# A layer's expert stage: scattered output rows in place of give-back matmuls, and a routing that runs into the first gather

## The chip, the core and the metric

The kernel runs on one core of a Trainium2 chip. The metric is the device time of one execution in microseconds (us); the runs shown are three executions, and their median is quoted. TensorE (PE), VectorE (DVE), ScalarE (ACT), GpSimd (POOL) and SyncE (SP) each run their own list of instructions and meet at semaphores.

## What is computed

One decoder layer for 256 prompt tokens and 64 sample tokens. The change touches its last part, the expert mixture, which the reference states as:

```python
def hier_moe(h, lp):
    x = h.reshape(Bn * T, D)
    g_logits = (x @ lp['router_group_w'] + lp['router_group_b']).astype(jnp.float32)
    g_star = jnp.argmax(g_logits, axis=-1)
    ...
    top_v, top_i = lax.top_k(e_logits, INNER_TOP_K)
    ...
    hid = jax.nn.silu(jnp.einsum('nd,edf->nef', x, lp['expert_w1'])) * jnp.einsum('nd,edf->nef', x, lp['expert_w3'])
    y = jnp.einsum('nef,efd->nd', hid * gate[:, :, None], lp['expert_w2'])
    return y.reshape(Bn, T, D)
...
    x = x + hier_moe(rms_norm(x, lp['norm_ffn']), lp)
```

A token takes one of 4 groups, and 2 of that group's 4 experts. D is 2048, an expert is 512 wide, all data are float32.

## The kernel before, in words

Two functions come last: `phase_route` (L2115) picks the experts, `phase_moe` (L2326) computes them. Between them stands a barrier of all engines.

**Routing.** PE turns the residual rows `x1` (L2163), DVE multiplies by the norm's gain (L2224), PE makes 20 logits a token (L2155, L2174). ACT writes the normed rows `h2` (L2195), and SP stores them to DRAM as `h2_rows` (L2148). DVE ranks group and expert logits with small linked instructions (L2246 to L2262), takes gates out of ACT's exponentials (L2265 to L2274), counts tokens (L2276, L2277), fills the plan of work (L2279 to L2300) and the place of each token (L2302 to L2319). PE's L2178 counts the tokens ahead of each one in its group, L2180 all of a group. ACT also makes the rounded upper part (`w_high`, L150) of the first four chunks of weights, which are in memory already.

**Items.** Tokens are worked on by item: up to 128 tokens of one group. This input gives 4 items. For each item DVE builds a 0/1 matrix `Dm` (L2557, `places`), PE multiplies it with the token numbers (L2410, `token_ids`), DVE casts them (L2575), and POOL gathers the 128 rows by an indirect DMA from `h2_rows` (L2375, behind a one-element instruction L2374) into `X`. PE turns `X` (L2417); ACT and DVE split it into two parts with the gain (L2520, L2564). This is done for item 0 ahead of the loop and for the next item inside it: places at chunk 14 and 15 (`PLACES_AT`), turns and splits at chunks 41 to 46.

**Chunks.** An item has 48 chunks of weights of 1 MB, in the order w1, w3, w2 of its experts. SP loads a chunk into a ring of 4 buffers (L2034) when DVE is done with the chunk four before (`w_low`); ACT makes the upper part when PE has used the slot four before; DVE makes the lower part (L154); PE runs 12 matmuls of 512 columns (L159 to L161). ACT and DVE are three chunks ahead of PE (`AHEAD`).

**Giving back.** At the end of an item the output is in `ex_Y`. ACT and DVE split it into two parts (L2613 and the line above), and in the next item's chunks 1 to 13 (`BACK_AT`), twelve times, PE puts two matmuls with the turned `DT` into bank B (`give_back`, L2423, L2424) and DVE adds 128 or 64 rows of 512 to `x1` (L2571). In item 0 these add zeros, from buffers that POOL clears (L2365 to L2367). `DT` comes from three transposes at chunk 14 (L2462) and a DVE cast (L2597). Behind the last item the twelve run once more by themselves (L2506, L2617), and SP stores `x1` (L2400).

**Order of the start.** DVE does `places(0)`, `take_ids(0)`, the four lower parts of the first chunks, then the splits of X; each lower part lets SP load one chunk.

Of the kernel before, what the change touches and what calls it, by code (L numbers as in the profile page):

```python
# [60 lines left out]
def constants():  # L61
# [33 lines left out]
    c["token_id"] = (p[:, None] + P * np.arange(3)[None, :]).astype(f)  # L95
# [2019 lines left out]
def phase_route(nc, m, io):  # L2115


    with ExitStack() as ctx:
        sb = lambda n, sh: ctx.enter_context(nc.sbuf_tensor(n, sh, F32))
        h2T, rw, rb = sb("rt_h2T", [P, KT, T]), sb("rt_w", [P, KT, 32]), m.rt_b  # L2120
        fold2, fold = sb("rt_fold2", [P, 64]), sb("rt_fold", [P, 32])
        tot, rms, rstd, part = sb("ffn_sum", [P, 3]), sb("ffn_rms", [P, 3]), sb("ffn_rstd", [P, 3]), sb("rt_part", [P, T])
        lg, le = sb("rt_lg", [P, 3, 4]), sb("rt_le", [P, 12, 4])
        c1, c2 = sb("rt_c1", [P, 12, 4, 4]), sb("rt_c2", [P, 12, 4, 4])
        rk, oh, sel = sb("rt_rank", [P, 12, 4]), sb("rt_onehot", [P, 3, 4]), sb("rt_sel", [P, 12, 4])
        mg, eg, gs, gp = sb("rt_mg", [P, 3]), sb("rt_eg", [P, 3, 4]), sb("rt_gs", [P, 3]), sb("rt_gp", [P, 3])
        me, ex, es, gt = sb("rt_me", [P, 12]), sb("rt_ex", [P, 12, 4]), sb("rt_es", [P, 12]), sb("rt_gate", [P, 12, 4])
        pos, cnt, nt, start, nx = sb("rt_pos", [P, 3, 4]), sb("rt_cnt", [P, 4]), sb("rt_nt", [P, 4]), sb("rt_start", [P, 4]), sb("rt_nx", [P, 4])
        actv, wst, w_t, w_g = sb("rt_active", [P, ITEMS, 4]), sb("rt_wst", [P, ITEMS, 4]), sb("rt_wtile", [P, ITEMS]), sb("rt_wgroup", [P, ITEMS])
        big = sb("rt_big", [P, 3, ITEMS, 4])  # L2130
        has, plan = sb("rt_has", [P, 3, ITEMS]), sb("rt_plan", [1, 8])
        tps = ctx.enter_context(nc.psum_tensor("rt_tps", [P, 2, 512], F32))
        lps = ctx.enter_context(nc.psum_tensor("rt_lps", [P, 3, 512], F32))
        pps = ctx.enter_context(nc.psum_tensor("rt_pps", [P, 64], F32))
        kps = ctx.enter_context(nc.psum_tensor("rt_kps", [P, 512], F32))
# [14 lines left out]
        def _(pe):  # L2150
            def logits_of(k0):

                pe.wait_ge(stored, 3 * (k0 // 4) + 3)
                for j in range(4):
                    mm = pe.matmul(kps[32 * j:32 * j + 32, :T], rw[:, k0 + j, :], h2T[:, k0 + j, :], start=(k0 == 0), stop=(k0 == KT - 4))  # L2155
                return mm

            for n, (t, k0) in enumerate(jobs):
# [3 lines left out]
                for j in range(4):  # L2162
                    mm = pe.transpose(tps[:, n % 2, j * P:j * P + r], m.x1[:r, t, (k0 + j) * P:(k0 + j + 1) * P], m.const("ident")[:r, :r])  # L2163
# [12 lines left out]
            for t in range(3):  # L2176
                for t2 in range(t + 1):
                    pe.matmul(pps[:, 4 * t:4 * t + 4], m.const("before" if t2 == t else "ones"), oh[:, t2, :], start=(t2 == 0), stop=(t2 == t))  # L2178
            for t in range(3):
                mm = pe.matmul(pps[:, 12:16], m.const("ones"), oh[:, t, :], start=(t == 0), stop=(t == 2))  # L2180
            mm.then_inc(counted, 1)

        @block.scalar
        def _(act):
            def split(n):
                act.wait_ge(m.ex_landed[n], 16)
                split_high(act.copy, m.high[n][:], m.ring[n][:]).then_inc(m.ex_high, 1)
# [595 lines left out]
```

## Time and profile before

| what | us |
|---|---|
| runs (median, lowest, highest of 3) | 1849.82, 1848.37, 1851.28 |
| profiled execution, span | 1848.2 |
| PE busy, DVE busy, ACT busy, POOL busy | 1548.8, 1154.3, 831.7, 255.0 |
| from the end of the layer's output projection to the first expert matmul | 1171.7 to 1229.7 |
| first expert matmul to the last give-back | 1229.7 to 1843 |

Times of rows are counted from the span's start. "Chunk 4 of item 0" starts with its first L159. Matmul records are longer than the distance to the next one, as they are pipelined, so the distance from start to start is read. PEclk is the granted TensorE clock: 1.00 is 2.4 GHz, 0.50 is 1.2 GHz.

### The profile page before, as it was taken

What the parts mean: (1) busy time and instruction counts of PE and PEld (TensorE: products, weight loads), DVE (VectorE), ACT (ScalarE), POOL (GpSimd) and SP (SyncE); (2) the same over time, 40 slices, a digit from 0 to 9 for tenths busy, and PEclk for the clock granted to TensorE, in tenths of its full rate; (3) what the DMA queues carried; (4) which work ended last, traced back from release to release, by engine and by line L of the source; (5) the groups of instructions that cost most, each with busy time, mean ns of one, the idle gap of its engine ahead of it and who ended that gap; (6) DMA issues with size and microseconds to landing.
All of it is one profiled execution on the core that took longest, in us unless ns stands there. A gap on an engine that the chain in (4) does not pass through costs nothing. (4 is left out here: it accounts for less than half of the span.)

```text
span 1848.2 us, 28212 instructions
## 1 busy us (share of the span) xinstructions
PE 1548.8 (84%) x9312; PEld 1224.3 (66%) x9312; DVE 1154.3 (62%) x1673; ACT 831.7 (45%) x1079; POOL 255.0 (14%) x350
## 2 busy tenths in 40 slices
PE   3899999989968988877414599759999999999997
PEld 2799998555547765554302477547887787788786
DVE  4243342564323656656797734467899789889788
ACT  4132231343424634433202423435776677677575
POOL 0100002443110025654420000010000000000000
PEclk9999999999965769989657699869999999999999
DMA  5844458999633548996100563149999999999996
GB/s 161 227 145 132 144 143 147 176 160 150 91 80 62 212 85 187 212 206 166 22 0 4 160 228 127 66 153 324 354 358 319 336 367 325 346 376 331 324 366 251
DMA packets 325268, 370.73 MB, mean 201 GB/s; under 512 B 193829, under 2 KB 227906, under 8 KB 314834
## 3 DMA queue, kind: packets, MB, share of 16 engines
q1 hardware_dynamic: 309506, 326.66, 58.4%
q0 software_dynamic: 14544, 43.01, 10.3%
q8 instruction: 31, 0.51, 0.1%
q10 hardware_dynamic: 1152, 0.26, 0.1%
q14 instruction: 35, 0.29, 0.1%
HBM read 361.79 MB, written 19.47 MB: 206 GB/s over the span
## 5 line engine op out<-in xcount | busy, mean ns | idle before, releaser
L154 DVE TENSOR_TENSOR w_low<-w_raw,w_high 128x2048 fp32r<-128x2048 f32 x212 | 484.7, 2290 | 115.6 <-ACT w_high L150 115.0
L150 ACT CAST w_high<-w_raw 128x2048 fp32r<-128x2048 f32 x212 | 405.3, 1916 | 196.0 <-PE ex_A L161 98.0
L159 PE MATMUL ex_A<-w_high,ex_XT_high 128*128 128x512 f32 x512 | 204.5, 399 | 0.0
L160 PE MATMUL ex_A<-w_low,ex_XT_high 128*128 128x512 f32 x512 | 203.0, 397 | 0.0
L161 PE MATMUL ex_A<-w_high,ex_XT 128*128 128x512 f32 x512 | 202.8, 396 | 0.0
L159 PE MATMUL proj_acc<-w_in_high,hT_high 128*128 128x296 f32 x448 | 135.2, 302 | 14.0 <-DVE w_in_low L154 14.0
L450 POOL DMA_DIRECT2D cmp_pages<-in_cache_kv_cmp x128 | 87.6, 688 | 384.1 <-issue 384.1
L160 PE MATMUL proj_acc<-w_in_low,hT_high 128*128 128x296 f32 x448 | 135.1, 302 | 0.0
L161 PE MATMUL proj_acc<-w_in_high,hT_low 128*128 128x296 f32 x448 | 134.8, 301 | 0.0
L573 PE MATMUL cmp_zps<-cmp_xT,cmp_w1s 128*128 128x512 f32 (+1 forms) x288 | 119.4, 570 | 10.3 <-DVE cmp_xT L627 6.7
L154 DVE TENSOR_TENSOR w_in_low<-w_in_slot,w_in_high 128x1184 fp32r<-128x1184 f32 x56 | 76.5, 1390 | 80.2 <-ACT w_in_high L150 80.2
L159 PEld LDWEIGHTS ex_A<-w_high,ex_XT_high 128*128 128x128 f32 x512 | 97.3, 190 | 22.8
L161 PEld LDWEIGHTS ex_A<-w_high,ex_XT 128*128 128x128 f32 x512 | 97.1, 190 | 22.8
L160 PEld LDWEIGHTS ex_A<-w_low,ex_XT_high 128*128 128x128 f32 x512 | 97.1, 190 | 22.2
L159 PE MATMUL ex_Y<-w_high,ex_hT_high 128*128 128x512 f32 x256 | 105.9, 414 | 0.0
L150 ACT CAST w_in_high<-w_in_slot 128x1184 fp32r<-128x1184 f32 x56 | 64.9, 1185 | 85.7 <-PE proj_acc L341 58.5
L160 PE MATMUL ex_Y<-w_low,ex_hT_high 128*128 128x512 f32 x256 | 102.9, 402 | 0.0
L161 PE MATMUL ex_Y<-w_high,ex_hT 128*128 128x512 f32 x256 | 102.8, 402 | 0.0
L573 PEld LDWEIGHTS cmp_zps<-cmp_xT,cmp_w1s 128*128 128x128 f32 x288 | 52.9, 198 | 68.8 <-issue 53.8
L159 PEld LDWEIGHTS proj_acc<-w_in_high,hT_high 128*128 128x128 f32 x448 | 85.4, 191 | 14.5 <-DVE w_in_low L154 14.4
L160 PEld LDWEIGHTS proj_acc<-w_in_low,hT_high 128*128 128x128 f32 x448 | 85.5, 191 | 0.0
L161 PEld LDWEIGHTS proj_acc<-w_in_high,hT_low 128*128 128x128 f32 x448 | 85.4, 191 | 0.0
(526 smaller groups left out, 2819.4 us busy)
## 6 DMA issues: line engine op xcount, KB each, us to landing
w_raw<-in_expert_w SPq DMA_DIRECT2D x196, 1024.0 KB, 5.3
w_in_slot<-in_w_in SPq DMA_DIRECT2D x56, 592.0 KB, 4.9
cmp_pages<-in_cache_kv_cmp POOLq DMA_DIRECT2D x128, 128.0 KB, 7.7
cmp_pages<-in_cache_kv_cmp SPq DMA_DIRECT2D x128, 128.0 KB, 6.6
w_raw<-in_w_out SPq DMA_DIRECT2D x16, 1024.0 KB, 7.0
sel_k_rows<-in_cache_kv_sel POOLq DMA_DIRECT2D x64, 128.0 KB
sel_k_rows<-in_cache_kv_sel SPq DMA_DIRECT2D x64, 128.0 KB, 3.7
sel_v_rows<-in_cache_kv_sel SPq DMA_DIRECT2D x64, 128.0 KB, 3.6
```

The lines of the kernel that those rows point to most:

```text
L150: return copy(high.bitcast(F32R), x)
L154: return dve.tensor_tensor(low.bitcast(F32R), x, high, ALU.subtract)
L159: pe.matmul(out, r(a_high), r(b_high), start=start, stop=False)
L160: pe.matmul(out, r(a_high), r(b_low), start=False, stop=False)
L161: return pe.matmul(out, r(a_low), r(b_high), start=False, stop=stop)
L450: eng.dma_start(view(m.cmp_pages[u][(j % 2) * 64:(j % 2) * 64 + 64, j // 2, r2 * HD:], (P, 8), (1, HD)), page[r2]).then_inc(m.cmp_pages_in ...
L573: mm = pe.matmul(view(zps[:, kv, :], (q.hb, NKV), (16, q.tiles), (1, 16)), m.w1[:, kv, rp, :], mov, start=(rp == 0), stop=(rp == 7))
```

## The change

It does the following:

1. The two phases become one; no barrier stands between them, and banks and buffers are shared.
2. `h2_rows` holds the raw `x1`, stored at once. ACT no longer writes normed rows; the norm's factor goes into the gates (`gate5`, a fifth column) and into the scale of the Silu.
3. DVE's order: group logits and their ranks, then the expert logits, then the places of item 0 straight out of PE's counts (`first_places`), the ids, and then the plan. Then it waits for the first quarter of X (`x_made`), does the first lower part, the splits of X, the second lower part, the expert ranks and gates, lower parts 3 and 4, and the slots.
4. PE takes the gates at chunk 1 and not ahead of chunk 0.
5. No give-back: ACT copies X to `Xres` at chunk 2; at the end of the item DVE adds `Xres` to `ex_Y` into `ysb`; POOL scatters `ysb` by two indirect DMAs straight to the outputs, rows of the other output being out of bounds and left out. DVE makes the row numbers at chunk 8 (`SENT_BY`), behind a wait for the scatter before (`rows_free`). The DT transposes, POOL's clearing, the final twelve give-backs and SP's stores go.

POOL, new:

```diff
+            pool.tensor_tensor(fold[:], fold2[:, :32], fold2[:, 32:], ALU.add).then_inc(folded, 1)
+            pool.sem_inc(paused, 1)
+            pool.sem_inc(rows_free, 1)
+            pool.wait_ge(m.h2_out, 48)
+
+            def fetch(w, at):
+                pool.wait_ge(id_ready, w + 1)
+                pool.wait_ge(paused, at)
+                pool.tensor_tensor(pause[:], eps[:1], eps[:1], ALU.mult).then_inc(paused, 1)
+                pool.indirect_dma_start(out=X, out_offset=None, in_=io["h2_rows"],
+                                        in_offset=bass.IndirectOffsetOnAxis(ap=idx[:, :1], axis=0)).then_inc(x_in, 16)
+
+            fetch(0, 1)
+            items = count(pool)
+            with pool.Fori(0, items) as w:
+                pool.wait_ge(x_made, w * 4 + 4)
+                pool.wait_ge(res_ready, w + 1)
+                fetch(w + 1, w * 2 + 2)
+                pool.wait_ge(rows_ready, w + 1)
+                pool.wait_ge(y_added, w * 4 + 8)
+                pool.wait_ge(paused, w * 2 + 3)
+                pool.tensor_tensor(pause[:], eps[:1], eps[:1], ALU.mult).then_inc(paused, 1)
+                for out, rows, at in ((io["y_prompt"], SEQ, to_prompt), (io["y_sample"], NTS, to_sample)):
+                    pool.indirect_dma_start(out=dram(out, 0, (D, rows), (1, D)), out_offset=bass.IndirectOffsetOnAxis(ap=at[:, :1], axis=0),
+                                            in_=view(ysb[:], (1, D)), in_offset=None, bounds_check=rows - 1, oob_is_err=False).then_inc(y_sent, 16)
+                pool.wait_ge(y_sent, w * 32 + 32)
+                pool.sem_inc(rows_free, 1)
```

SP:

```diff
             for t in range(3):
-                sp.wait_ge(scaled, t + 1)
-                sp.dma_start(dram(io["h2_rows"], t * P * D, (D, ROWS[t]), (1, D)), m.h2[:ROWS[t], t, :]).then_inc(m.h2_out, 16)
+                sp.dma_start(dram(io["h2_rows"], t * P * D, (D, ROWS[t]), (1, D)), m.x1[:ROWS[t], t, :]).then_inc(m.h2_out, 16)
+            sp.sem_inc(w_low, RING)
...
+            with sp.Fori(0, count(sp)) as w:
+                load(w, w, range(RING, CHUNKS))
+                load(w, w + 1, range(CHUNKS, CHUNKS + RING))
```

PE:

```diff
-            def give_back(n, bank):
...
+            pe.wait_ge(id_ready, 1)
             pe.wait_ge(x_in, 16)
             for q in range(4):
-                if q == 3:
-                    pe.wait_ge(id_ready, 1)
                 turn_x(q)
...
                 pe.wait_ge(x_low, w * 4 + 4)
-                for t in range(3):
-                    mm = pe.matmul(B[:, 1, :NE], Dm[:ROWS[t], t, :], m.gate4[:ROWS[t], t, :], start=(t == 0), stop=(t == 2))
-                mm.then_inc(g_made, 1)
...
                         if e == 0:
-                            pe.wait_ge(y_low, w * 4 + 4)
+                            pe.wait_ge(y_added, w * 4 + 4)
...
-                        if n in BACK_AT:
-                            u = BACK_AT[n]
...
-                            give_back(u, B[:, u % 2, :]).then_inc(back, 1)
-                        if n == PLACES_AT:
-                            pe.wait_ge(added, w * 12 + 12)
+                        if n == 1:
+                            pe.wait_ge(rt.gates_ready, 1)
                             for t in range(3):
-                                mm = pe.transpose(B[:, 0, t * P:t * P + ROWS[t]], Dm[:ROWS[t], t, :], I[:ROWS[t], :ROWS[t]])
-                            mm.then_inc(D_turned, 1)
+                                mm = pe.matmul(B[:, 1, :NE + 1], Dm[:ROWS[t], t, :], m.gate5[:ROWS[t], t, :], start=(t == 0), stop=(t == 2))
+                            mm.then_inc(g_made, 1)
                         if n == PLACES_AT + 1:
+                            pe.wait_ge(g_ready, w + 1)
                             pe.wait_ge(D_ready, w + 2)
                             token_ids()
```

ACT:

```diff
+            def split_first(n):
+                act.wait_ge(landed[n], 16)
+                split_high(act.copy, high[n][:], ring[n][:]).then_inc(w_high, 1)
...
+            split_first(0)
+            split_first(1)
+            split_first(2)
+            act.wait_ge(sub_done, 1)
+            act.activation(rt.eg[:], rt.eg[:], ACT.Exp)
+            act.activation(rt.ex[:], rt.ex[:], ACT.Exp).then_inc(rt.exps, 1)
+            split_first(3)
...
+                    if n == 2:
+                        act.wait_ge(y_added, w * 4 + 4)
+                        act.copy(Xres, X).then_inc(res_ready, 1)
...
-                        act.activation(s1[:], A[:, 0, :], ACT.Silu).then_inc(silu, 1)
+                        else:
+                            act.wait_ge(g_ready, w + 1)
+                        act.activation(s1[:], A[:, 0, :], ACT.Silu, scale=gsl[:, NE:NE + 1]).then_inc(silu, 1)
...
-                act.wait_ge(free, used("w2", NE - 1, w))
-                for c in range(4):
-                    split_high(act.copy, yh[:, c, :], Y[:, c, :]).then_inc(y_high, 1)
```

DVE (the routing's arithmetic, cut into `route_plan`, `route_slots` and `route_gates`, is left out: its instructions stay, with two more in the gates):

```diff
                 dve.wait_ge(id_made, w + 1)
-                dve.tensor_copy(idx[:], B[:, 1, 508:509]).then_inc(id_ready, 1)
-
-            places(0)
-            dve.sem_inc(y_low, 4)
+                dve.tensor_copy(idv[:], B[:, 1, 508:509])
+                dve.tensor_scalar(idx[:], B[:, 1, 508:509], -1.0, 0.0, ALU.add, ALU.max).then_inc(id_ready, 1)
+
+            first_places()
+            dve.wait_ge(counted, 1)
+            v.mark(dve.tensor_copy(rt.pos[:], view(pps, (4, 3), (1, 4))))
+            v.link(dve.tensor_copy(rt.cnt[:], cps))
             take_ids(0)
-            for n in range(RING):
-                split(0, n)
+            dve.sem_inc(y_added, 4)
+            route_plan(dve, v, m, rt)
+            dve.wait_ge(x_made, 1)
+            split(0, 0)
             for q in range(4):
                 split_x(0, q)
+            split(0, 1)
+            rank(le[:], 12, rk[:])
+            v.link(ts(rt.sel[:], rk[:], 1.5, None, ALU.is_lt))
+            route_gates(dve, v, m, rt)
+            split(0, 2)
+            split(0, 3)
+            route_slots(dve, v, m, rt)
             with dve.Fori(0, count(dve)) as w:
-                dve.wait_ge(g_made, w + 1)
-                dve.tensor_copy(gsl[:], B[:, 1, :NE]).then_inc(g_ready, 1)
                 for n in range(CHUNKS):
-                    if n in BACK_AT:
-                        u = BACK_AT[n]
-                        dve.wait_ge(back, w * 12 + (u + 1))
-                        add_back(u, B[:, u % 2, :], added)
+                    if n == 1:
+                        dve.wait_ge(g_made, w + 1)
+                        dve.tensor_copy(gsl[:], B[:, 1, :NE + 1]).then_inc(g_ready, 1)
                     if n + AHEAD >= RING:
                         split(w, n + AHEAD)
                     mat, e = order[n // 4]
+                    if n == SENT_BY:
+                        dve.wait_ge(rows_free, w + 1)
+                        dve.wait_ge(id_ready, w + 1)
+                        dve.tensor_scalar(off[:, 0:1], idv[:], 0.5, 1e6, ALU.is_lt, ALU.mult).then_inc(slot_ready, 1)
+                        dve.tensor_scalar(off[:, 1:2], idv[:], SEQ + 0.5, 1e6, ALU.is_lt, ALU.mult).then_inc(slot_ready, 1)
+                        dve.wait_ge(slot_ready, w * 3 + 3)
+                        dve.scalar_tensor_tensor(out=to_prompt[:], in0=idv[:], scalar=-1.0, in1=off[:, 0:1], op0=ALU.add, op1=ALU.add)
+                        dve.scalar_tensor_tensor(out=to_sample[:], in0=idv[:], scalar=-1.0 - SEQ, in1=off[:, 1:2], op0=ALU.add, op1=ALU.add).then_inc(rows_ready, 1)
                     if n == PLACES_AT:
-                        dve.wait_ge(D_turned, w + 1)
...
-                        places(w + 1)
+                        dve.tensor_copy(sl[:], view(m.slot[:, 0, bass.ds(w + 1, 1)], (SLOTS, 3))).then_inc(slot_ready, 1)
+                        dve.wait_ge(slot_ready, w * 3 + 4)
+                        mark_places()
...
+                dve.wait_ge(free, used("w2", NE - 1, w))
+                dve.wait_ge(res_ready, w + 1)
                 for c in range(4):
-                    dve.wait_ge(y_high, w * 4 + (c + 1))
-                    split_low(dve, ysb[:, c, :], Y[:, c, :], yh[:, c, :]).then_inc(y_low, 1)
+                    dve.tensor_tensor(ysb[:, c, :], Y[:, c, :], Xres[:, c * 512:(c + 1) * 512], ALU.add).then_inc(y_added, 1)
                 split(w, CHUNKS + AHEAD)
-            for n in range(12):
-                dve.wait_ge(last_back, n + 1)
-                add_back(n, (A if n % 4 < 2 else B)[:, n % 2, :], last_added)
```

DVE around the first gather, from the places of item 0 on (`ex_token` are the row numbers, `w_low` the lower parts); before:

```order
L2554 COPY ex_slot<-token_slots 128x3
L2557 TENSOR_SCALAR ex_D<-cpack,ex_slot 128x128 x3
L2575 CAST ex_token<-ex_B 128x1
L154 TENSOR_TENSOR w_low0<-w_raw0,w_high0 128x2048
L154 TENSOR_TENSOR w_low1<-w_raw1,w_high1 128x2048
L154 TENSOR_TENSOR w_low2<-w_raw2,w_high2 128x2048
L154 TENSOR_TENSOR w_low3<-w_raw3,w_high3 128x2048
L2564 SCALAR_TENSOR_TENSOR ex_XT<-ex_A,feat,ex_XT_high 128x128 x8
L2564 SCALAR_TENSOR_TENSOR ex_XT<-ex_B,feat,ex_XT_high 128x128 x8
```

and now, from the end of the plan on (the ids stand ahead of the plan):

```order
L2140 CAST work_plan<-rt_plan 1x8
L154 TENSOR_TENSOR w_low0<-w_raw0,w_high0 128x2048
L2540 SCALAR_TENSOR_TENSOR ex_XT<-ex_A,feat,ex_XT_high 128x128 x8
L2540 SCALAR_TENSOR_TENSOR ex_XT<-ex_B,feat,ex_XT_high 128x128 x8
L154 TENSOR_TENSOR w_low1<-w_raw1,w_high1 128x2048
L2502 TENSOR_TENSOR rt_c1<-rt_le 128x192
```

The lower parts of chunks 1 to 4 stood between the ids and the splits of X; one now stands there, behind the plan.

PE at chunk 0's last matmuls and chunk 1's first in the loop; before:

```order
L159 MATMUL ex_A<-w_high,ex_XT_high 128x512
L160 MATMUL ex_A<-w_low,ex_XT_high 128x512
L161 MATMUL ex_A<-w_high,ex_XT 128x512
L2423 MATMUL ex_B<-ex_y_high,ex_DT 128x512
L2424 MATMUL ex_B<-ex_y,ex_DT 128x512
L2488 REGISTER_ALU
L159 MATMUL ex_A<-w_high,ex_XT_high 128x512
L160 MATMUL ex_A<-w_low,ex_XT_high 128x512
L161 MATMUL ex_A<-w_high,ex_XT 128x512
```

and now:

```order
L159 MATMUL ex_A<-w_high,ex_XT_high 128x512
L160 MATMUL ex_A<-w_low,ex_XT_high 128x512
L161 MATMUL ex_A<-w_high,ex_XT 128x512
L2381 MATMUL ex_B<-token_gates,ex_D 128x5 x3
L2405 REGISTER_ALU
L159 MATMUL ex_A<-w_high,ex_XT_high 128x512
L160 MATMUL ex_A<-w_low,ex_XT_high 128x512
L161 MATMUL ex_A<-w_high,ex_XT 128x512
```

The two give-back matmuls have gone and the gates' matmul stands in their place.

POOL ahead of its loop, before:

```order
L2365 MEMSET ex_DT 128x384
L2366 MEMSET ex_y_high 128x2048
L2367 MEMSET ex_y 128x2048
L2374 TENSOR_TENSOR ex_pause<-eps 1x1
L2375 DMA proj<-h_rows,ex_token 128x2048
L2361 TENSOR_LOAD work_plan
```

and inside its loop now:

```order
L2272 ISA
L2273 TENSOR_TENSOR ex_pause<-eps 1x1
L2274 DMA proj<-h_rows,ex_token 128x2048
L2284 REGISTER_ALU
L2285 REGISTER_ALU
L2286 TENSOR_TENSOR ex_pause<-eps 1x1
L2288 DMA y_prompt<-ex_y,ex_prompt_row 256x2048
L2288 DMA y_sample<-ex_y,ex_sample_row 64x2048
```

The clearing is gone; behind the gather of the next item come two scatters.

## Rows read from the trace of the kernel before

**Rows 1.** Windows in the loop: length, busy times (instructions), PEclk, DMA share, GB/s

```profile
1445.00:1505.00 60.00, 60.00 (x264) 48.60 (x263) 50.48 (x25) 42.73 (x26) 0.00 (x0) 1.00 0.98 358
...
1750.00:1810.00 60.00, 60.00 (x266) 48.66 (x265) 51.42 (x27) 42.61 (x26) 0.00 (x0) 1.00 1.00 371
```

**Rows 2.** Timeline 1190 to 1230 us, all engines: start, duration, engine, line, tile

```profile
1190.94 2.38 PE L2178 MATMUL rt_pps<-rt_onehot,cpack 128*128 128x4 f32 x12 [2.61 <-DVE rt_onehot L2254]
...
1203.79 3.67 DVE L2557 TENSOR_SCALAR ex_D<-cpack,ex_slot 128x128 f32<-128x128 f32 x3
...
1207.52 1.52 PE L2410 MATMUL ex_B<-cpack,ex_D 128*128 128x1 f32 x6 [12.92 <-DVE ex_D L2557]
...
1209.15 8.89 DVE L154 TENSOR_TENSOR w_low<-w_raw,w_high 128x2048 fp32r<-128x2048 f32 x4
...
1209.38 2.11 POOL L2374 TENSOR_TENSOR ex_pause<-eps 1x1 f32<-1x1 f32 x1 [1.99 <-issue]
...
1211.65 2.94 POOL L2375 DMA_INDIRECT proj<-h_rows,ex_token  x1 [0.17 <-issue]
...
1223.05 2.18 ACT L2520 ACTIVATE ex_XT_high<-ex_A,feat 128x128 fp32r<-128x128 f32 x8 [25.18 <-PE ex_A L2417]
...
1224.23 2.16 DVE L2564 SCALAR_TENSOR_TENSOR ex_XT<-ex_A,feat,ex_XT_high 128x128 fp32r<-128x128 f32 x8 [6.19 <-ACT ex_XT_high L2520]
...
1228.52 1.23 PE L2437 MATMUL ex_B<-token_gates,ex_D 128*128 128x4 f32 x6 [2.95 <-DVE ex_XT L2564]
```

**Rows 3.** Windows: the routing's gates, its slots, chunk 0 of item 0; columns as rows 1

```profile
1194.30:1196.20 1.90, 0.30 (x2) 0.21 (x1) 1.61 (x11) 1.90 (x2) 0.00 (x0) 0.50 0.00 0
...
1200.10:1202.80 2.70, 0.00 (x0) 0.00 (x0) 2.32 (x15) 0.00 (x0) 0.00 (x0) 0.50 0.00 0
...
1229.70:1234.80 5.10, 5.10 (x13) 4.04 (x13) 0.16 (x1) 0.00 (x0) 0.00 (x0) 0.50 0.00 0
```

**Rows 4.** The gathers of rows by their line: duration ns min/median/max, landing

```profile
DMA to landing us min/median/max: 7.2/7.3/10.2
```

**Rows 5.** DMA issues 1123 to 1140 us: count, size, median us from issue to landing

```profile
w_raw<-in_expert_w SPq DMA_DIRECT2D x2, 1024.0 KB, 5.5
```

**Rows 6.** Timeline of POOL at the gather for item 3

```profile
1587.36 0.97 POOL L2375 DMA_INDIRECT proj<-h_rows,ex_token  x1
```

**Rows 7.** Timeline of PE: first matmuls of four chunks (4 of item 0; 19, 20 of item 1; 0 of item 2)

```profile
1245.50 0.39 PE L159 MATMUL ex_A<-w_high,ex_XT_high 128*128 128x512 f32 x1
...
1448.90 0.39 PE L159 MATMUL ex_A<-w_high,ex_XT_high 128*128 128x512 f32 x1
...
1451.69 0.40 PE L159 MATMUL ex_A<-w_high,ex_XT_high 128*128 128x512 f32 x1
...
1533.42 0.50 PE L159 MATMUL ex_A<-w_high,ex_XT_high 128*128 128x512 f32 x1
```

**Rows 8.** Window at chunk 15 of item 0

```profile
1280.00:1290.00 10.00, 7.85 (x25) 6.05 (x24) 5.29 (x8) 2.14 (x2) 1.17 (x2) 0.68 0.91 334
```

**Rows 9.** Timeline of ACT, then DVE, then PE, around chunk 15 of item 2

```profile
1579.24 1.91 ACT L150 CAST w_high<-w_raw 128x2048 fp32r<-128x2048 f32 x1 [1.21 <-PE ex_Y L161]
...
1583.40 0.49 DVE L2597 CAST ex_DT<-ex_B 128x320 fp32r<-128x320 f32 x1
...
1586.79 0.15 DVE L2575 CAST ex_token<-ex_B 128x1 int32<-128x1 f32 x1
...
1584.73 0.92 PE L2410 MATMUL ex_B<-cpack,ex_D 128*128 128x1 f32 x6 [2.15 <-DVE ex_D L2557]
...
1585.57 0.50 PE L159 MATMUL ex_Y<-w_high,ex_hT_high 128*128 128x512 f32 x1
```

**Rows 10.** Waits in the loop, 1230 to 1832 us: total us, times, longest

```profile
ACT w_high L150 <- DMA w_raw<-in_expert_w: 3.0, 3, 1.4
```

**Rows 11.** Timeline of DVE behind the last item

```profile
1831.50 2.48 DVE L154 TENSOR_TENSOR ex_y<-ex_Y,ex_y_high 128x512 fp32r<-128x512 f32 x4
...
1833.95 2.29 DVE L154 TENSOR_TENSOR w_low<-w_raw,w_high 128x2048 fp32r<-128x2048 f32 x1
```

More of the change, by code:

```diff
@@ new lines, in route_slots @@
+def route_slots(dve, v, m, rt):
+    tt, ts, red = dve.tensor_tensor, dve.tensor_scalar, dve.tensor_reduce
+    big, actv, oh, pos, has, w_t = rt.big, rt.actv, rt.oh, rt.pos, rt.has, rt.w_t
+    v.link(tt(pos[:], pos[:], oh[:], ALU.mult))
+    slot = view(m.slot[:], (SLOTS, 3), (1, ITEMS))
+    for t in range(3):
+        v.mark(tt(big[:, t], view(actv[:, 0, :], (4, ITEMS), (1, 4)), view(pos[:, t, :], (0, ITEMS), (1, 4)), ALU.mult))
+    v.wait()
+    v.mark(dve.memset(m.slot[:], -1.0))
+    v.wait()
+    v.link(red(slot, big[:], AX_X, ALU.add))
+    for t in range(3):
+        v.mark(tt(big[:, t], view(actv[:, 0, :], (4, ITEMS), (1, 4)), view(oh[:, t, :], (0, ITEMS), (1, 4)), ALU.mult))
+    v.wait()
+    v.link(red(has[:], big[:], AX_X, ALU.add))
+    v.link(ts(w_t[:], w_t[:], float(P), None, ALU.mult))
+    v.link(tt(slot, slot, view(w_t[:], (0, 3), (1, ITEMS)), ALU.subtract))
+    v.link(ts(slot, slot, 1.0, None, ALU.add))
+    v.link(tt(slot, slot, has[:], ALU.mult))
+    v.link(ts(slot, slot, -1.0, None, ALU.add))
@@ L2129, in phase_route @@
[L2129 to L2135, printed above, removed]
+        rk, rt.oh, rt.sel = sb("rt_rank", [P, 12, 4]), sb("rt_onehot", [P, 3, 4]), sb("rt_sel", [P, 12, 4])
@@ new lines, in phase_moe @@
+        rt.big = sb("rt_big", [P, 3, ITEMS, 4])
+        rt.has, rt.plan = sb("rt_has", [P, 3, ITEMS]), sb("rt_plan", [1, 8])
+        ring, high, low = m.ring, m.high, m.low
+        Dm = sb("ex_D", [P, 3, P])
+        with nc.sbuf_tensor("rt_h2T", [P, KT, T], F32) as h2T:
+            pass
+        XT, XTh, hT = sb("ex_XT", [P, KT, P]), sb("ex_XT_high", [P, KT, P]), sb("ex_hT", [P, 2, 4, P])
+        sl, gsl = sb("ex_slot", [P, 3]), sb("ex_gate", [P, NE + 1])
+        s1, hid, hTh = sb("ex_silu", [P, 512]), sb("ex_hid", [P, 512]), sb("ex_hT_high", [P, 2, 4, P])
@@ L2547, in _ @@
         def _(dve):
+            v = Chain(dve, v_step)
+            tt, ts, red = dve.tensor_tensor, dve.tensor_scalar, dve.tensor_reduce
+            v.mark(dve.memset(lg[:], 0.0))
+            v.link(dve.memset(le[:], 0.0))
+            for n, (t, k0) in enumerate(jobs):
+                r = ROWS[t]
+                dve.wait_ge(turned, n + 1)
+                tt(h2T[:, k0:k0 + 4, t * P:t * P + r], view(tps[:, n % 2, :], (P, 4), (1, r)), view(m.feat[:, g0 + k0:], (1, 4), (0, r)), ALU.mult).then_inc(stored, 1)
+                if n == 5:
+                    dve.wait_ge(summed, 1)
+                    red(tot[:], m.ffn_ssq[:], AX_X, ALU.add).then_inc(totalled, 1)
+                if n == 8:
+                    dve.wait_ge(rooted, 1)
+                    v.link(dve.reciprocal(rt.rstd[:], rms[:]))
```

382 lines of the change are left out of this document (140 added, 242 removed).

## The prediction

> **What bounds the kernel now.** I read the windows of the loop first. In sixty microseconds PE is busy for sixty, at the full clock, DVE for 49 to 51, ACT for 43, and the DMA engines show a share of 0.98 to 1.00 at 358 to 371 GB/s [rows 1]. PE sets the pace there and the transfers are close behind. The waits agree: in the whole loop ACT waited for loads 3 times, 3.0 us in all [rows 10]. From chunk 19 to chunk 20 of an item is 2.79 us for 12 matmuls [rows 7], so a matmul costs 0.2325 us. Chunks 1 to 13 have 14 matmuls each.
>
> Then the places of the next item. In item 2, ACT and DVE each finish a weight chunk ahead of them (ACT 1579.24 + 1.91, then DVE until the cast at 1583.40), `ex_DT` is cast, `ex_D` is made, and PE has waited 2.15 us when it can take the ids [rows 9]. In item 0 the granted clock falls to 0.68 on the mean of the ten us around it [rows 8].
>
> Last the start, where PE has no weights to work on. PE begins the counts at 1190.94, `ex_D` stands only at 1207.5 (its three instructions took 3.67 us beside POOL's clearing), the ids leave PE at 1209.04, and POOL's one-element instruction takes 2.11 us beside the four lower parts (1209.15 to 1218.04). The gather is issued at 1211.65 in 2.94 us [rows 2] and lands 10.2 us after its start [rows 4], at 1221.85. XT and the gates follow, and chunk 0 starts when the gates' matmul ends, at 1228.52 + 1.23 = 1229.75 [rows 2].
>
> **The start, step by step.** PE's first counts end at 1190.94 + 2.38 = 1193.32 [rows 2]. Between them and the ids now stand some four linked instructions for the slot and three for D. Eleven such in the gates took 1.90 us, 0.17 each [rows 3], and slot and D inside an item 0.84 us, from the end of the cast at 1583.89 to PE's 1584.73 [rows 9]; POOL clears nothing any more, so I take this price and not the 3.67. D is there at about 1194.6, ids leave PE 1.52 us later at 1196.1 and DVE at about 1196.4. From the end of the ids (1586.94) to the gather's issue is 0.42 us inside an item [rows 6, 9]: the issue is at 1196.9. `h2_rows` must be stored by then; it is stored straight from `x1`, without ACT's norm, and I count no wait. DVE has only the plan's small instructions beside the gather, so the issue takes 0.97 us [rows 6] and not 2.94.
>
> The landing is unknown in this setting. Above stands the 10.2 us that it took, below the 5.5 us of a load of the same 1 MB with little beside it [rows 4, 5], perhaps 5.0. Four loads start beside it in the kernel before, and none now (SP waits for lower parts, which come later), so I take 6.0, near the lone load, under the 7.2 of the gathers inside items. It lands at 1202.9. The Trainium skill (DMA: Bandwidth & Descriptors, Anatomy of one DMA — SWDGE (gpsimd) path) fits a GpSimd DMA as 2.0 us plus bytes by 436 GB/s; for 1 MB that gives 4.4 us, an estimate, and a sum 1.6 us lower. No gather in this trace came near it, so the sum stays with the rows.
>
> From the landing to X's first quarter split by ACT were 1.2 us. DVE then does one lower part (2.29 [rows 11]), and needs 4.3 us for the 16 splits (1224.23 to the gates' matmul, 1228.52 [rows 2]): 1202.9 + 1.2 + 2.3 + 4.3 gives 1210.7, and chunk 0 at about **1211**. SP, which waits for lower parts, sends the load of chunk 4 at about 1206.5, that of chunk 5 at 1213 and two more at 1219 and 1221.5, where the first four left between 1211.4 and 1218 before. Each lands 5.5 us later [rows 5], and the last is needed for the lower part of chunk 7 at about 1231: covered, by 4 us, which is what a later third or fourth lower part would use up.
>
> Chunk 0 runs at the low clock for 5.1 us as before [rows 3], to 1216. DVE meanwhile owes the second lower part (2.3), expert ranks (2.1, a dozen linked instructions), gates (1.9 [rows 3], two more instructions): they stand at 1217, PE stalls 1 us there and spends 1.23 on them. Two lower parts (4.4), slots (2.7 [rows 3]), the loop's entry (0.9, an estimate) and the lower part of chunk 4 (2.3) end at 1227.3. PE's side is 1218.2 + 3 × 2.79 = 1226.6, and more if the clock rises late. I take chunk 4 at 1228.0, against 1245.50 [rows 7]: **−17.5**.
>
> **Inside the items.** A removed pair costs 2 × 0.2325 = 0.465 us. Item 0 has eight left from chunk 4 on (−3.7), and the transposes before the places go (−0.5): **−4.2**. In items 1 to 3 chunk 0 to chunk 15 takes 52.15 us in item 2 [rows 7, 9]. Without pairs and transposes it is 15 × 2.79 = 41.9, the gates' matmul 0.75 at full clock, ids 0.84 and a stall for `ex_D`. The chain that ends that stall (ACT behind PE's chunk, DVE, D) is shorter only by the cast's 0.49 and PE arrives earlier by as much, so the stall goes on: 2.5. The sum is 46.0, and 0.4 for turns of the loop makes 46.4: 5.75 less. Ahead of chunk 0 the gates' 0.75 go, so each item gives −6.5, three **−19.5**.
>
> Small things have cover. DVE loses 48 adds and gets a few small instructions; ACT gets a copy and loses the split of Y; both have 9 us of idle time in sixty [rows 1]. If that were gone, a copy of the size of a cast (1.91 [rows 9]) would show in each item, some 6 us. The scatter adds some 0.65 MB an item to 49 MB of transfers: 2 us of DMA an item, hidden under PE's stalls at the places; up to 6 if not.
>
> **The end.** DVE's last splits of Y end at 1831.50 + 2.48 = 1834.0 [rows 11]; the adds take their place. One last lower part follows (1833.95, 2.29 [rows 11]). POOL's one-element instruction meets it as the first one met the lower parts (2.11 us, done as the first of four ended), so I count 1836.3 and two issues of 0.97. The second is given at about 1837.8 and lands 6 us later: end 1844.0 against the span's 1848.2, **−4.2**; −6.3 if it meets nothing and lands in 5, 0 if it lands in 10.
>
> **Sum.** −17.5 − 4.2 − 19.5 − 4.2 = −45.4, so 1802.8 for a span of 1848.2. The span stands 1.6 below the median of the runs: I forecast **1804**, faster by 2.5%.
>
> **Rivals.** *Transfers become the bound.* PE would ask for 1.05 MB every 2.79 us, 376 GB/s, in every chunk, where chunks 1 to 13 now leave room. For: shares of 0.98 to 1.00 [rows 1]. Against: PE, not the loads, paced those windows, with 3.0 us of waiting [rows 10]. An item moves 48 chunks, a gather and a scatter, 52 MB; at the 358 GB/s of the slower window [rows 1] 145.3 us. Two items, from chunk 0 of item 2 at 1533.42 [rows 7] to DVE's work behind item 3 at 1831.50 [rows 11], take 149.0 each, 142.5 with my change; so three items lose 2.8 each, 8.4 us: about **1812.5**. The Trainium skill (DMA: Bandwidth & Descriptors, Where 436 GB/s comes from) says that between HBM and SBUF about 358 GB/s a core binds, which would give this same time. The trace has a window of sixty us at 371 GB/s [rows 1], over that figure, so I don't take it as a wall.
>
> *The start gives part back.* The gather lands in 10.2 us all the same [rows 4], or the clock stays at 1.2 GHz through chunks 1 to 3, since PE has a stall behind chunk 0. The first is 4.2 us, the second 3 × 2.3 = 6.9 less what DVE's chain takes anyway: 1809 to **1811**.
>
> *Slower: the scatter's completion holds up DVE.* At chunk 8 DVE waits for `rows_free`, which POOL gives when both scatters of the item before have landed; behind it on DVE stand all lower parts, and behind those SP's loads and PE. Between the adds and that place lie eight chunks, 22 to 23 us, and I estimate 4 us more that DVE is ahead of PE (one chunk and a half). If the two scatters take S us from the adds to their landing, three items lose S − 27 each, and the end S − 10. The gathers land in 7.2 to 10.2 us [rows 4], which makes an estimate of 12 to 19 for both and costs the items nothing. The balance with the 45.4 gained is at S = 34; with S = 38, 3 × 11 + 28 = 61 gives **1865**. That wants scatters at a third of the gathers' speed or less, and nothing in the trace looks so.
>
> *The change does not do what it says*: DVE's wait for X does come ahead of its first lower part and chunks 1 to 13 do lose their pairs in the lists of instructions, so I give this no chance of its own.
>
> **How the numbers follow.** Forecast 0.70, transfers 0.15, the start 0.10, slower 0.03, none of these 0.02. Where forecast and rivals hold 1802 to 1813, the unknown landing (1 us below, 4 above), the low clock (1 either way), the stall at the places (its 2.5 gone altogether, 4 times: 10 less) and cover gone or both milder rivals together (6 to 7 above 1812.5) widen it: **1794 to 1819**. A measurement of this kernel tells about 0.2%, 3.7 us, from no change. Faster 0.96: all but the slow rival and 0.01; same 0.01; slower 0.03.
>
> **What would show it.** The gather issued at about 1197 in 1 us and landed at 1203; chunk 0 at 1211 and chunk 4 at 1228. Twelve matmuls and 2.79 us a chunk in chunks 1 to 13. PE waiting about 2.5 us for `ex_D` once an item. ACT waiting for loads a few us in all; if it is tens, the transfers bind. DVE not waiting at chunk 8, and the scatters landed in 6 to 10 us. Behind the last chunk some 14 us to the end. I am wrong if chunk 0 starts after 1216, if an item stays above 145 us, or if DVE's wait at chunk 8 shows at all.

## The result: 1.6% faster, just above the range

The changed kernel took 1819.06 us (median of 4 runs, 1815.97 to 1821.09) against 1849.25 (4 runs): 0.9841 of the time before, interval 0.9815 to 0.9868. Its profiled execution has a span of 1815.7. On another chip the pair gave 1814.41 and 1845.37 (0.9822, 0.9796 to 0.9847).

What comes ahead of the expert stage differs between profiled executions by up to six us, though its code is the same. So all stages here are counted from the last matmul of the output projection, which is at 1171.25 before and at 1171.02 now: 676.9 us to the end of the span before, **644.7** now. By the prediction's sum it would have been 1802.8 − 1171.25 = 631.5: that sum is 13.2 too low.

The start and the end came nearly as forecast. Timeline of the changed kernel: start, duration, engine, line, tile; in brackets how long the engine had waited, and for what.

```profile
1196.20 1.09 POOL L2274 DMA_INDIRECT proj<-h_rows,ex_token  x1 [0.56 <-issue]
...
1202.60 1.94 PE L2358 MATMUL ex_A<-cpack,proj 128*128 128x128 f32 x8 [7.62 <-DMA proj<-h_rows,ex_token]
...
1203.72 2.29 DVE L154 TENSOR_TENSOR w_low<-w_raw,w_high 128x2048 fp32r<-128x2048 f32 x1 [4.76 <-PE ex_A L2358]
...
1210.28 0.79 PE L159 MATMUL ex_A<-w_high,ex_XT_high 128*128 128x512 f32 x1 [4.04 <-DVE ex_XT L2540]
...
1226.90 0.50 PE L159 MATMUL ex_A<-w_high,ex_XT_high 128*128 128x512 f32 x1 [1.07 <-DVE w_low L154]
...
1804.56 2.48 DVE L2602 TENSOR_TENSOR ex_y<-ex_Y,proj 128x512 f32<-128x512 f32 x4
...
1807.21 2.08 POOL L2286 TENSOR_TENSOR ex_pause<-eps 1x1 f32<-1x1 f32 x1 [99.45 <-DVE ex_y L2602]
...
1809.44 1.00 POOL L2288 DMA_INDIRECT y_prompt<-ex_y,ex_prompt_row  x1 [0.16 <-issue]
```

The gather is issued in 1.1 us and not 2.94, PE has X 6.4 us after that issue began, chunk 0 starts at 1210.28 (forecast 1211) and chunk 4 at 1226.90 (forecast 1228); these answer to [rows 2, 7]. Behind the last item POOL's small instruction takes 2.08 us and ends with DVE's lower part (1809.24), as [rows 11] let expect, and the end comes 12.5 us behind the last chunk (forecast 14).

The miss lies inside the items. Waits from 1200 to 1830 us: total us, times, longest.

```profile
ACT w_high L150 <- DMA w_raw<-in_expert_w: 47.1, 43, 3.2
...
PE ex_B L2351 <- DVE ex_D L2526: 10.0, 4, 2.8
...
PE ex_Y L159 <- DVE ex_hT L154: 5.1, 4, 1.4
```

ACT waited for loads 43 times where [rows 10] has 3. Windows of the changed kernel: item 2; chunks 8 to 15 of it; chunk 15 alone (columns as in rows 1).

```profile
1509.75:1656.54 146.79, 142.85 (x621) 114.98 (x620) 121.80 (x88) 104.53 (x75) 8.24 (x5) 0.98 0.99 359
1532.99:1563.84 30.85, 26.91 (x107) 21.25 (x106) 24.58 (x22) 18.27 (x11) 1.18 (x2) 0.89 1.02 382
1558.87:1563.84 4.97, 4.97 (x13) 3.92 (x13) 1.01 (x3) 0.00 (x0) 1.18 (x2) 0.54 1.03 355
```

The DMA engines have hardly any rest in the item (share 0.99 over the whole of it), and chunk 15 runs at a mean clock of 0.54. PE's stop ahead of it, for the places of the next item, and the chain of the weights that makes PE wait at chunk 12 (PE, ACT and DVE):

```profile
1557.42 1.52 PE L2351 MATMUL ex_B<-cpack,ex_D 128*128 128x1 f32 x6 [2.76 <-DVE ex_D L2526]
...
1558.87 0.80 PE L159 MATMUL ex_Y<-w_high,ex_hT_high 128*128 128x512 f32 x1
...
1545.98 0.50 PE L159 MATMUL ex_Y<-w_high,ex_hT_high 128*128 128x512 f32 x1 [1.19 <-DVE ex_hT L154]
...
1541.01 1.91 ACT L150 CAST w_high<-w_raw 128x2048 fp32r<-128x2048 f32 x1 [0.63 <-DMA w_raw<-in_expert_w]
1542.83 0.57 ACT L150 CAST ex_hT_high<-ex_B 128x512 fp32r<-128x512 f32 x1
...
1545.17 0.68 DVE L154 TENSOR_TENSOR ex_hT<-ex_B,ex_hT_high 128x512 fp32r<-128x512 f32 x1
```

ACT waits for a load at 1541.01, so the turned hid behind it is late, and PE loses 1.2 us at chunk 12.

The table gives stretches of PE's chunks from first matmul to first matmul, of single profiled executions (the last item to the end of its last matmul); the numbers of all kernels stand together, since the experiments are read by them. How far single executions of one kernel lie apart can be read from two pairs: the changed kernel and experiment 9 differ by 0.1 us in the last column, experiments 4 and 10 by 3.6, and single stretches by up to 1.8.

| kernel | chunk 0 | chunk 4 | item 2: chunks 8 to 11 | 14 to 17 | 22 to 25 | items 1, 2, 3 | projection to end |
|---|---|---|---|---|---|---|---|
| before | 58.4 | 74.3 | 12.95 | 14.48 | 11.15 | 150.9, 147.7, 148.9 | 676.9 |
| changed | 39.3 | 55.9 | 12.99 | 17.77 | 11.33 | 147.0, 146.8, 146.6 | 644.7 |
| 1 late ids | 39.5 | 56.4 | 13.62 | 12.08 | 12.38 | 141.9, 142.8, 140.8 | 628.4 |
| 2 padded | 39.3 | 56.6 | 13.04 | 16.17 | 11.32 | 147.9, 149.5, 149.7 | 651.1 |
| 3 no scatter | 39.3 | 55.9 | 12.95 | 14.92 | 11.27 | 144.0, 144.3, 146.3 | 633.1 |
| 4 beside | 41.7 | 56.4 | 13.70 | 17.67 | 11.27 | 146.4, 147.4, 146.9 | 644.5 |
| 5 early places | 39.3 | 55.9 | 13.63 | 12.04 | 12.89 | 142.9, 143.3, 145.2 | 632.1 |
| 6 late turn | 39.6 | 56.6 | 12.01 | 12.08 | 16.65 | 141.3, 145.3, 140.3 | 629.9 |
| 7 before, late ids | 57.7 | 72.4 | 12.96 | 12.04 | 11.26 | 145.7, 145.5, 144.9 | 658.4 |
| 8 half loads | 39.3 | 55.9 | 11.64 | 16.18 | 11.27 | 143.7, 143.7, 143.8 | 631.5 |
| 9 changed again | 39.4 | 56.0 | 13.57 | 17.15 | 11.33 | 146.9, 146.8, 147.0 | 644.8 |
| 10 beside again | 41.7 | 56.5 | 13.76 | 16.50 | 11.33 | 145.2, 146.3, 146.0 | 640.9 |
| 11 late, beside | 41.6 | 56.5 | 13.68 | 12.08 | 12.66 | 140.5, 143.1, 144.5 | 629.9 |
| 12 half, late | 39.3 | 55.9 | 11.64 | 12.08 | 11.27 | 139.6, 139.6, 139.7 | 615.0 |

Chunk 0 and chunk 4 are those of item 0, from the projection's last matmul. The last column, from there to the end of the span, is called the stage below.

### The profile page after: what moved, and what is told of

Its sections match the earlier page's. It is cut to its first block and busy times, and to the rows that moved or that the text cites. A ratio compares the mean times of both kernels' runs of the same rounds, so it can differ in the third digit from the quotient of the medians.

```text
span 1815.7 us, 27838 instructions
## 1 busy us (share of the span) xinstructions
PE 1519.5 (84%) x9180; PEld 1198.5 (66%) x9180; DVE 1115.4 (61%) x1633; ACT 824.2 (45%) x1064; POOL 273.1 (15%) x359
## 5 line engine op out<-in xcount | busy, mean ns | idle before, releaser
L159 PE MATMUL proj_acc<-w_in_high,hT_high 128*128 128x296 f32 x448 | 135.8, 303 | 15.4 <-DVE w_in_low L154 15.4
```

The source lines that it names most:

```text
L159: pe.matmul(out, r(a_high), r(b_high), start=start, stop=False)
```

## The experiments

All edits are to the changed kernel, except in the seventh.

**1. Late ids.** PE takes the next item's ids at chunk 17.

```diff
+IDS_AT = 17
-                        if n == PLACES_AT + 1:
+                        if n == IDS_AT:
                             pe.wait_ge(g_ready, w + 1)
                             pe.wait_ge(D_ready, w + 2)
                             token_ids()
...
-                    if n == PLACES_AT + 1:
+                    if n == IDS_AT:
                         take_ids(w + 1)
```

> PE takes the ids of the next item at chunk 17 and not at chunk 15; the places are made where they were. Theory S (PE's stop for the places, and the low clock behind it, are a loss by themselves): chunks 14 and 15 take 5.6 us together in place of 10.9 to 12.2, the ids 0.8 at chunk 17, so each item gives 4.5 to 5.5 us: 1799 us (1796 to 1802). Theory L (the loads can't come faster from chunk 8 on): most of it comes back as PE or ACT waiting for weights in chunks 14 to 22; each item gives 1 to 3 us: 1807 to 1815.

Measured: 1803.62 us, 0.9774 of before (0.9726 to 0.9822); stage 628.4. The time lies between the two forecasts. Chunks 14 to 17 take 12.08 in all four items, as theory S has it; but part of theory L shows at once, as the wait and the window of item 2 tell:

```profile
ACT w_high L150 <- DMA w_raw<-in_expert_w: 115.2, 117, 2.8
```

```profile
1503.66:1646.46 142.80, 140.38 (x622) 112.78 (x621) 121.48 (x88) 104.46 (x75) 8.56 (x5) 1.00 1.00 367
```

Chunks 8 to 11 stay long, and chunks 22 to 25 now wait: 15.1 us in item 0, 12.4 in item 2. Over the four items chunks 14 to 17 gain 21.2 us, and 5.3 of them are lost again in chunks 22 to 25.

**2. Padded.** Two idle matmuls come back in chunks 1 to 11.

```diff
                         pe.wait_ge(w_low, w * CHUNKS + (RING + n + 1))
+                        if n == 1:
+                            pe.wait_ge(y_added, w * 4 + 4)
+                        if n in (1, 2, 3, 4, 5, 6, 7, 8, 9, 10, 11):
+                            for j in range(2):
+                                pe.matmul(Y[:, j, :], XTh[:, j, :].bitcast(F32R), high[n % RING][:, j, :].bitcast(F32R), start=True, stop=True)
```

> The changed kernel, with two idle matmuls of 512 columns in each of chunks 1 to 11 (11 pairs, 5.1 us of PE an item), where the kernel before had its give-back: no adds, no transposes. Theory S: PE's time in these chunks is the item's time, so 4 x 5.1 = 20 us more: 1839. Theory L (loads pace chunks 8 to 17, what PE saves it waits for later): chunks 1 to 7 grow by 3.3 us an item, but the waits at chunks 9, 11 and 14 shrink by 2 to 4 us: 1823 to 1830.

Measured: 1826.28 us, 0.9884 (0.9865 to 0.9904); stage 651.1, 6.4 us more than the changed kernel for 20.5 us of work on PE. Theory L. In items 1 to 3 chunks 0 to 7 take 4.35 us more: eight pairs, and 0.6 us of a wait that the padding itself brings, since its matmuls write `ex_Y` and DVE must have read it first. Chunks 8 to 11 take 13.04 with three pairs in them (1.4 us); without pairs and waits they take 11.64 (experiment 8), so no wait is left there. Some two thirds of the pairs' cost come back, as waits at chunks 8 to 11 that are gone and as shorter chunks 14 to 17 (16.17 and 14.61 us, where the changed kernel has 16.5 to 17.8), which hold the stop and the low clock.

**3. No scatter.**

```diff
-                for out, rows, at in ((io["y_prompt"], SEQ, to_prompt), (io["y_sample"], NTS, to_sample)):
-                    pool.indirect_dma_start(...)
-                pool.wait_ge(y_sent, w * 32 + 32)
```

> The scatters are left out, so nothing of the expert stage's output is written. The end loses 5 to 6 us in any case. If the scatters' 0.65 MB and their packets are what makes loads 8 to 11 late (landing 9 to 10 us): these land in 5 to 7 us, chunks 8 to 11 of items 1 to 3 take 11.6 to 12 us and not 12.8 to 14.5, 1805 us or less. If PE's faster pace alone makes them late: chunks 8 to 11 stay at 13 us, as in item 0, which has no scatter beside it: 1810 to 1813.

Measured: 1805.63 us in one run, between the two forecasts; stage 633.1, 11.6 less, of which 5.7 at the end (6.9 us behind the last chunk and not 12.5). Chunks 8 to 11 take 11.76, 12.95 and 12.45 in items 1 to 3, against 14.47, 12.99 and 12.82; experiment 9, the changed kernel again, has 13.00, 13.57 and 12.52. Neither line came out whole: item 1 loses its wait, items 2 and 3 keep most of it, and in item 2 chunk 15 is at the full clock (2.9 us and not 5.0), which the edit need not have brought. The loads tell more: the three that leave some 9 to 15 us into items 1 to 3, where the scatters run, land in 8.1 to 11.1 us in the changed kernel, in 5.9 to 8.5 without scatters and in 5.1 to 5.4 in the kernel before. So the scatters add to the wait, and are not the whole of its cause.

**4 and 10. Lower parts beside the gather.** The ordering of the start is undone.

```diff
             take_ids(0)
             dve.sem_inc(y_added, 4)
+            for n in range(RING):
+                split(0, n)
             route_plan(dve, v, m, rt)
-            dve.wait_ge(x_made, 1)
-            split(0, 0)
             for q in range(4):
                 split_x(0, q)
-            split(0, 1)
...
             route_gates(dve, v, m, rt)
-            split(0, 2)
-            split(0, 3)
```

> DVE does the first four lower parts right behind the ids, beside the first gather, as the kernel before, all else as changed. Forecast by the rows: POOL's small instruction 2.1 us and the issue 3 us beside the lower parts, landing 7 to 10 us with four loads beside it, chunk 0 at 1213 to 1217 in place of 1210.3; but DVE then owes less ahead of chunk 4, so chunk 4 at 1228 to 1231 in place of 1226.9: 1 to 4 us slower. Rival: the ordering is worth nothing, because DVE's work is only moved behind: chunk 4 within 1 us of 1226.9, the same time.

> Lower parts beside the first gather once more, timed more often. If the ordering is worth nothing: the same ratio as the changed kernel within 0.2%, since chunk 4 of item 0 starts at the same distance from the output projection within 0.6 us. If chunk 0, which was 2.4 us later, sets the time: 2 us or 0.13% slower than the changed kernel.

> The changed kernel as it is, to stand beside the next run: 0.984 of the kernel before (0.981 to 0.987), 643 to 647 us from the output projection to the end.

Measured: 0.9815 (0.9789 to 0.984) alone; side by side on one chip 0.9816 (0.9786 to 0.9847), the changed kernel 0.9822 (0.9796 to 0.9847). No difference that the runs can tell, so the rival's line and not the forecast of 1 to 4 us. POOL in experiment 4:

```profile
1192.90 2.15 POOL L2273 TENSOR_TENSOR ex_pause<-eps 1x1 f32<-1x1 f32 x1 [19.48 <-DVE ex_token L2547]
...
1195.22 2.95 POOL L2274 DMA_INDIRECT proj<-h_rows,ex_token  x1 [0.17 <-issue]
```

The small instruction takes 2.15 us and the issue 2.95 beside the lower parts, as in [rows 2], and chunk 0 starts 2.4 us later (41.7 and 39.3). But chunk 4 starts at 56.4 and 55.9: with the lower parts done early DVE owes less between them, and PE has no wait at chunk 4. The 4 us at the stage's end in experiment 10 are not from the start; in it the clock did not fall in item 1 (chunks 14 to 17 in 14.84).

**5. Early places.**

```diff
+MARK_AT = 12
-                    if n == PLACES_AT:
+                    if n == MARK_AT:
                         dve.tensor_copy(sl[:], view(m.slot[:, 0, bass.ds(w + 1, 1)], (SLOTS, 3))).then_inc(slot_ready, 1)
```

> DVE makes the places at chunk 12 and not at 14; PE takes the ids at chunk 15 as before, and need not stop for them. If the stop is what lets the clock fall: ids 0.8 us, chunk 15 at 2.8, chunks 14 to 17 in 12.1 us as with the late ids, from the end of the output projection to the end 628 us (624 to 632) where the changed kernel has 644.7 and the late ids 628.4. If the ids' six small matmuls let it fall: chunk 15 stays at 4.5 to 5.3, chunks 14 to 17 in 14 to 14.7, 636 to 639 us.

Measured: 1805.97 us, 0.9752 (0.9713 to 0.9791); stage 632.1, at the upper end of what was expected. The ids, at chunk 15:

```profile
1547.01 0.81 PE L2352 MATMUL ex_B<-cpack,ex_D 128*128 128x1 f32 x6
```

No wait, 0.81 us, chunks 14 to 17 in 12.04 in every item. So the stop, and not the small matmuls, is what precedes the low clock. It does not always bring it: chunk 15 took 2.88 to 2.89 us behind a stop of 2.15 in item 2 of the kernel before, of 2.3 in item 1 of experiment 2, of 2.6 in item 2 of experiment 3 and of 2.5 in item 1 of experiment 10.

**6. Late turn.** Experiment 1, and at chunk 10 ACT and DVE take the turned hid first.

```diff
-                    if n + AHEAD >= RING:
+                    if n + AHEAD >= RING and n != 10:
                         split(w, n + AHEAD)
...
                     if n in turn_at:
...
+                    if n == 10:
+                        split(w, n + AHEAD)
```

> Ids at chunk 17 as in the late ids, and ACT and DVE take the turned hid of the first expert ahead of the weights of chunk 13, not behind them. If PE's 1.2 to 1.6 us at chunk 12 are a matter of that order: chunk 11 takes 2.9 us and not 4.4, 1.3 us less an item, 623 us from the output projection to the end against 628.4. If the loads pace that stretch, the 1.3 us come back as waits for weights in chunks 12 to 26: 627 to 630.

Measured: 1801.66 us, 0.9724 (0.9682 to 0.9765); stage 629.9. Chunk 11 takes 2.80 in every item, and what that saves comes back at chunks 22 to 25: 13.0 and 16.7 us in items 1 and 2 against 11.6 and 12.4. The loads pace that stretch.

**7. The kernel before with late ids.** The edit of experiment 1 in the kernel before.

> The kernel before, with the ids taken at chunk 17. If the stop and the clock were a loss there too, which its free time on the loads lets one get back: chunks 14 to 17 in 12.1 us in place of 14.5 to 17.5, 4.3 us an item on the mean: 17 us less, 660 from the output projection to the end against 676.9. If part is given back to the loads: 665 to 670.

Measured: 1835.91 us, 0.9915 (0.9885 to 0.9945); stage 658.4, 18.5 less, of which 1.9 lie ahead of chunk 4 of item 0, where the edit changes nothing. Waits from 1200 to 1830:

```profile
ACT w_high L150 <- DMA w_raw<-in_expert_w: 39.6, 46, 1.9
```

ACT waits for loads 46 times, but PE loses nothing by it: chunks 8 to 11 and 22 to 25 take what they took. So a wait of ACT is no price by itself; what counts is whether it reaches PE. By the runs, taking the ids later was worth about half of the whole change: 14.4 us of 1850.31, where the change gave 30.2.

**8. Half loads.** Each load moves half of its chunk.

```diff
-        part, dst = src[:, c * P:(c + 1) * P, :].rearrange("e p n -> p (e n)"), view(m.ring[n % RING][:], (1, D))
+        part, dst = src[:, c * P:(c + 1) * P, :D // 2].rearrange("e p n -> p (e n)"), view(m.ring[n % RING][:], (1, D // 2))
...
-        part, dst = src[:, c * 512:(c + 1) * 512, :].rearrange("e (k p) n -> p (e k) n", p=P), m.ring[n % RING][:]
+        part, dst = src[:, c * 512:c * 512 + 256, :].rearrange("e (k p) n -> p (e k) n", p=P), m.ring[n % RING][:, :2, :]
```

> The changed kernel, loading only half of each weight chunk (0.5 MB; the rest of the slot keeps what was there, so the expert outputs are not the reference's). If the loads make the waits at chunks 9 and 11 and lengthen the stop at chunk 15: chunks 8 to 11 of items 1 to 3 in 11.7 us in place of 12.8 to 14.5, the stop for the places 2.0 to 2.3 us as in the kernel before, chunks 14 to 17 in 14.5 to 17; items of 142.5 to 145. If it is the order on DVE and ACT alone: chunks 8 to 11 in 12.8 or more, items 146 to 147 as now.

Measured: 1806.6 us in one run; stage 631.5, 13.2 less, and items 1 to 3 are alike to 0.2 us. Waits from 1200 to 1830:

```profile
PE ex_B L2351 <- DVE ex_D L2526: 9.2, 4, 2.3
...
ACT w_high L150 <- DMA w_raw<-in_expert_w: 2.2, 2, 1.5
```

Chunks 8 to 11 lose their wait; the stop is 2.3 us and the low clock behind it stays. A lower part takes 2.29 us and a cast of ACT 1.91 as with full loads, so the edit works through the landing of the loads and not through the engines. So the loads cost 13.2 us in the changed kernel. Half a load asks for half the rate and also lands sooner (3.7 us on the median and not 6.2), so this run does not tell a limit of the rate from a ring of four that is too short for the longer landing; no run has a deeper ring.

**11. Late ids, and lower parts beside the gather.** Both edits.

> Ids at chunk 17, and lower parts beside the first gather. With the stop gone, item 0 waits for loads in chunks 22 to 25 (15.1 us in place of 11.3). If the loads that leave late at the start (1206 to 1221) make that: 3 us less than with the late ids alone, 625 us from the output projection to the end. If throughput over the item makes it: 628 to 631, as the late ids alone.

Measured: 1802.88 us, 0.9768 (0.9746 to 0.9791); stage 629.9. Item 0 still waits at chunks 22 to 25 (15.7), so the loads' late leave at the start does not make that wait.

**12. Half loads and late ids.**

> Half loads and ids at chunk 17: neither loads nor the stop left (the expert outputs are not the reference's). Sum of stretches without a wait: 23.2 + 11.6 + 5.6 + 12.1 + 11.6 + 11.3 + 64.2 = 139.6 us an item; 616 from the output projection to the end. What the late ids alone are above it (12 us) is then what the loads still cost. If something else waits: above 620.

Measured: 1786.03 us in one run; stage 615.0. Window of item 2:

```profile
1492.56:1632.11 139.55, 139.55 (x621) 112.98 (x620) 121.71 (x88) 104.29 (x75) 8.23 (x5) 1.00 0.58 195
```

PE is busy for all of it, at the full clock, with ACT's copy and the scatters in it. The two costs add up: the loads 644.7 − 631.5 = 13.2 with the stop and 628.4 − 615.0 = 13.4 without; the stop and its clock 16.3 with full loads, 16.5 with half.

Experiments 5, 6 and 11 are faster than both kernels by their intervals, experiment 1 by its stage (its interval overlaps the changed kernel's); the four can't be told from each other. Side by side on one chip, all six runs of experiment 11 (median 1802.88 us) were faster than any of the changed kernel (median 1814.41).

## Why the prediction missed

- *The start* (−17.5 forecast, −18.4 measured at chunk 4): right, nearly row by row. The landing was taken as 6.0 us and came as 6.3; the loop's entry, put at 0.9, shows as a pause of 1.2 us.
- *Ordering*: that the lower parts must come behind the gather was in the sum only through chunk 0. At chunk 4, from which the rest counts, undoing it costs 0.5 us, and nothing in the time.
- *Removed pairs and transposes* (−4.2 and −6.5 an item): the step that failed. The prediction booked all that PE no longer does as time, and put what the loads take back at nothing. From chunk 4 of item 0 to the last matmul it took off 23.7 us, and the changed kernel took 8.3 less: 576.3 after 584.5. With half the loads it is 563.0, so 13.2 of the missing 15.4 us are the loads', and 2.2 are not.
- *What it had set aside*: the rival on transfers, with "PE, not the loads, paced those windows, with 3.0 us of waiting". The windows of [rows 1] lay in chunks that had no pairs before. In chunks 1 to 13 (all but chunk 10, which had no pair) PE had asked for 1.05 MB every 3.24 us, 324 GB/s, and at the stop for the places it had asked for nothing; that the windows of [rows 1] lived on what the loads got ahead there is argued, not shown. Without the pairs PE asks for 376 GB/s from the first chunk on, and the share of the DMA engines is 0.99 over item 2. An item's rate and not a stretch's was the row to read, here item 2 of the kernel before:

```profile
1533.42:1681.14 147.72, 145.19 (x648) 117.33 (x647) 128.93 (x96) 104.60 (x80) 1.16 (x2) 1.00 0.96 348
```

By its share of 0.96 at 348 GB/s the loads had 4% left, and the change was to take 4.4% off the item. "Small things have cover" held for the engines: experiment 12 has ACT's copy and DVE's small instructions in it, and PE has no wait in item 2. The prediction's own signs of being wrong came up: an item above 145 us (146.6 to 147.0), and ACT's waits for loads in the tens (47.1 us).
- *The rival "transfers become the bound"* had the mechanism and the place: 359 GB/s over item 2, where it took 358. Its 8.4 us stand against 13.2: items 1 to 3, which it counted, lose 9.2, and item 0, which it did not count, loses 4.0. Its chance of 0.15 was the error, and with it the end of the range: 1819.06 against 1819 (on the other chip, 1814.41 lay inside it). The rule of the Trainium skill (DMA: Bandwidth & Descriptors, Where 436 GB/s comes from), some 358 GB/s a core, spoke for it. As a wall the runs do not bear it out: 367 GB/s over item 2 of experiment 1, at a share of 1.00. As a price for an item it was near.
- *The stop at the places* was forecast as 2.5 us and was 2.3 to 2.8, right. The low clock behind it was left out of the sum. The prediction read chunk 15 in items 0 and 2 of the kernel before; it took 5.29, 5.28, 2.88 and 4.45 us in items 0 to 3, so item 2, from which the −6.5 was worked out, was the only one at the full clock. In the changed kernel all four are slow (5.29, 4.44, 4.97, 5.23), and with half loads too (4.26 to 4.46). In item 2 that is 1.6 us more than before; the rest of the 2.2 that the loads do not explain is not taken apart.
- *Luck*: that experiment 8 meets the sum's 631.5 us to the tenth is chance. Its items take 2.2 us more than the sum has, and its start and its end 0.8 and 1.4 us less.
- *The slower rival*: DVE's wait for `rows_free` is in no row of the waits. Inside the items the scatters land 9.2 to 11.6 us after their issue begins, and both have landed 15 to 17 us after the adds, inside the forecast 12 to 19; behind the last item they take 3.4.

## What to carry to other kernels

When the busiest engine is made faster, price each supply over a whole period of the loop, not over the stretch that looks tightest: a stretch in which the busy engine asks for less, or stops, is where the supply got ahead. A stop of the busy engine once a period cost twice here, in itself and in the clock behind it, 16.5 us in four items (experiments 8 and 12), and was undone by taking the result two chunks later; look for it before removing work, and in every turn of the loop, since the item that gave the price here was the one without the low clock. And judge an ordering at the point where both orders have done the same work, not at the first event it moves.

## What was not expected of the hardware

The clock. In the changed kernel, with the stop (2.3 to 2.8 us without matmuls on PE, then 0.8 to 1.5 us of one-column matmuls), the granted clock was 0.50 to 0.62 on the mean of the chunk behind; with the same small matmuls and no stop (experiment 5) that chunk ran in 2.88 us at the full clock. Stops of the same length were not followed by it in four places (experiment 5 names them), and what decides between them no run here shows.
